# Three VectorE operations in another order in the mixing loop of a hybrid decoder step

**Trace summary.** One profiled execution on the slowest core, in us unless ns is written; L12 is line 12 of the kernel. 1 busy time (PEld: TensorE's weight loads), 2 busy tenths in 40 slices (PEclk: granted clock), 3 DMA queues, 4 the chain that ended last, 5 costly groups with the idle time before them and its releaser, 6 DMA issues. The chain is left out here.

```text
span 1269.2 us, 23749 instructions
## 1 busy us (share of the span) xinstructions
PE 1170.7 (92%) x8831; PEld 926.5 (73%) x8831; DVE 783.1 (62%) x1391; ACT 591.9 (47%) x1066; POOL 198.2 (16%) x272
## 2 busy tenths in 40 slices
PE   7999999998789999999999867899999999989996
PEld 4659999996577787787787645677766666756775
DVE  3324455465876866857757355777767677745564
ACT  3321322421735345344344123777777667764332
POOL 1000000002131121120211102133222222210000
PEclk9999999998889999999999978999999999999998
DMA  6312337427122031130220178399999999952652
GB/s 220 102 39 68 100 99 195 123 95 228 29 74 74 31 103 47 57 103 7 96 87 2 51 284 341 144 354 371 377 378 366 373 366 365 359 185 95 218 176 80
DMA packets 92563, 217.75 MB, mean 172 GB/s; under 512 B 15043, under 2 KB 57755, under 8 KB 79438
## 3 DMA queue, kind: packets, MB, share of 16 engines
q1 hardware_dynamic: 74686, 174.04, 39.2%
q10 hardware_dynamic: 8320, 26.07, 5.6%
q0 software_dynamic: 9504, 16.93, 3.5%
HBM read 186.74 MB, written 47.81 MB: 185 GB/s over the span
## 5 line engine op out<-in xcount | busy, mean ns | idle before, releaser
L2004 DVE SCALAR_TENSOR_TENSOR expert_parts<-expert_weights,lasting,expert_parts 128x512 fp32r<-128x512 f32 x264 | 181.7, 749 | 47.1 <-ACT expert_parts L1996 32.8
L854 PE MATMUL psum<-split_parts 128*128 128x344 f32 x1224 | 197.9, 323 | 0.8 <-ACT project L656 0.8
L854 PEld LDWEIGHTS psum<-split_parts 128*128 128x128 f32 x1224 | 195.4, 190 | 1.8 <-issue 1.4
L1948 PE MATMUL psum<-expert_parts,row_parts 128*128 128x512 f32 x792 | 192.1, 399 | 4.3 <-DVE row_parts L1977 4.1
L1996 ACT ACTIVATE expert_parts<-expert_weights,lasting 128x512 fp32r<-128x512 f32 x264 | 172.9, 713 | 28.8 <-DMA expert_weights<-in_w_up 16.7
L1948 PEld LDWEIGHTS psum<-expert_parts,row_parts 128*128 128x128 f32 x792 | 148.4, 191 | 35.2 <-DVE row_parts L1977 4.3
L1966 PE MATMUL psum<-expert_weights,experts 128*128 128x512 f32 x264 | 119.2, 594 | 5.6 <-DMA expert_weights<-in_w_down 4.1
L1667 PEld LDWEIGHTS psum<-mix 64*64 64x64 f32 x2560 | 85.7, 136 | 36.9 <-issue 35.3
L1667 PE MATMUL psum<-mix 64*64 64x64 f32 x2560 | 96.9, 223 | 16.9 <-DVE mix L1237 5.7
L1966 PEld LDWEIGHTS psum<-expert_weights,experts 128*128 128x128 f32 x264 | 49.5, 189 | 57.3 <-issue 48.2
L1081 POOL TENSOR_TENSOR mix<-mix,lasting 128x8 f32<-128x8 f32 (+2 forms) x33 | 44.9, 1371 | 283.5 <-DVE mix L1185 214.1
(11 more groups left out here) (415 smaller groups left out, 1862.0 us busy)
## 6 DMA issues: line engine op xcount, KB each, us to landing
expert_weights<-in_w_gate SPq DMA_DIRECT2D x33, 1024.0 KB, 10.0
expert_weights<-in_w_up SPq DMA_DIRECT2D x33, 1024.0 KB, 22.2
expert_weights<-in_w_down SPq DMA_DIRECT2D x33, 1024.0 KB, 16.2
project<-in_w_in SPq DMA_DIRECT2D x17, 512.0 KB, 5.0
expert_weights<-ye_d SPq DMA_DIRECT2D x16, 512.0 KB, 6.5
conv_out_d<-project ACTq DMA_DIRECT2D x12, 512.0 KB, 3.1
mix<-conv_out_d SPq DMA_DIRECT2D x8, 768.0 KB, 7.5
cached<-in_x_prompt SPq DMA_DIRECT2D x8, 512.0 KB, 3.9
```

The costliest lines, as they stand in the source:

```text
L854: mm = nc.tensor.matmul(thirds(u)[:, b], w[:, u, k, :], x[:, k, b * TB:(b + 1) * TB], start=(i == 0 and k == 0), stop=(i == 2 and k == KD ...
L1948: mm = nc.tensor.matmul(bank(2 + s.v), x[s.v][:, k, :], w[:, k], start=(k == 0 and i == 0), stop=(k == KD - 1 and i == 2))
L2004: mm = nc.vector.scalar_tensor_tensor(wguL[:, k].rearrange("p (i n) -> p i n", i=2), wgu[s.u][:, :, k], g_ffn[:, k:k + 1], wguH[:, k].bitc ...
```

**Timings so far.**

| | before |
|---|---|
| time, median of 3 runs | 1279.39 us (1278.06 to 1279.65) |
| the profiled execution's own time | 1271.18 us |
| its span | 1269.2 us |
| granted clock, mean | 0.972 |
| TensorE matmul busy | 1170.7 us (92%) |
| VectorE busy | 783.1 us (62%) |
| ScalarE busy | 591.9 us (47%) |
| window 340 to 660 us (most of the mixing loop): TensorE, VectorE, ScalarE busy | 297.62, 228.52, 146.26 of 320 us, granted clock 0.99 |
| one tile, 474.64 to 487.91 us: TensorE, VectorE busy | 10.89, 12.77 of 13.27 us |

**Reference program.**

```
def sink_softmax(s, sink, mask):
    s = jnp.where(mask, s, -jnp.inf)
    m = jnp.maximum(jnp.max(s, axis=-1, keepdims=True), sink)
    p = jnp.exp(s - m)
    return p / (jnp.sum(p, axis=-1, keepdims=True) + jnp.exp(sink - m))
...
    sol = lax.linalg.triangular_solve(eye + A, rhs, left_side=True, lower=True, unit_diagonal=True)
    u, w = sol[..., :dv], sol[..., dv:]
...
    def step(S, inp):
        u_c, w_c, qk_c, qg_c, kd_c, gl_c = inp
        v_new = u_c - jnp.einsum('bhcd,bhde->bhce', w_c, S)
        o = jnp.einsum('bhcd,bhde->bhce', qg_c, S) + jnp.einsum('bhcj,bhje->bhce', qk_c, v_new)
        S = S * gl_c[..., None, None] + jnp.einsum('bhcd,bhce->bhde', kd_c, v_new)
        return S, o
...
    o = rmsnorm(o, dn_norm) * jax.nn.silu(dz.reshape(B, L, DN_HEADS, DN_DV).astype(jnp.float32))
...
    h = h + jnp.concatenate([o_att, o_dn], axis=-1) @ w_out
```

**Patch.** VectorE's list of one tile is reordered in three places. `state(t - 1)` goes ahead of `gated(t - 1)`. `low_delta(t - 1)` goes ahead of `largest(t, 1)`. The scaled values `vtok` go behind `fill(t, 3)`. Nothing else is changed, and the first tile has only the third of these.

```
@@ -1334,8 +1334,8 @@
                     fill(t, 0)
                     if not first:
+                        state(t - 1)
                         gated(t - 1)
-                        state(t - 1)
                     largest(t, 0)
                     fill(t, 1)
                     if not first:
@@ -1348,13 +1348,13 @@
                     fill(t, 2)
                     if first:
                         lows((0,))
+                    if not first:
+                        low_delta(t - 1)
                     largest(t, 1)
+                    fill(t, 3)
                     v.wait_ge(S("vraw"), t + 1)
                     v.wait_ge(S("v_kab"), t + 1)
                     V.tensor_tensor(vtok, vraw, bc(kab, HD), ALU.mult).then_inc(S("vtok"), 1)
-                    if not first:
-                        low_delta(t - 1)
-                    fill(t, 3)
                     denominators(t, 0)
                     v.wait_ge(S("egam"), t + 1)
                     v.wait_ge(S("kS_ps"), t + 1)
```

**Effect.** Run time went down by 0.83%.

The changed kernel takes 1268.07 us (median of 4 runs, 1266.22 to 1270.4) beside 1278.72 us of the kernel before (4 runs, 1277.9 to 1279.65): a ratio of 0.9917, 95% interval 0.9899 to 0.9936.

What follows compares the result with a forecast made beforehand. TensorE was taken as nearly always busy in the mixing loop, with short waits for VectorE. Seven tiles at 0.75 us, nothing for the state: 1279.4 - 5.2 = 1274.2 us, range 1271.5 to 1278.0.

Steps and rivals of the forecast that it cites:

- The wait for the low part: TensorE's 0.75 us wait before the state products (L1759) in each of seven mixing-loop tiles: claimed to go wholly, 5.2 us.
- The state's sum first: State's sum ahead of output squares: TensorE's 0.6 us wait a tile in the first level shrinks, but gain is nothing.
- The scaled values behind the fourth fill: VectorE's scaled values moved behind the fourth fill: that fill starts 0.4 us earlier; the values are needed late in the tile.
- The later second largest and its exponentials: Second largest scores end 0.7 us later, exponentials too; claimed needed only by transposes near the tile's end.
- 7 x 0.75 = 5.2 us: Total gain over seven mixing-loop tiles: 0.75 us each from the low part's wait, nothing for the state.

Runs made afterwards that it cites:

- third trace of the kernel before: The kernel before, nothing changed, run and traced once more: one time, 1278.99 us, span 1277.1 us.

**Why the prediction was wrong.**

The direction was right, and so was the wait that goes; the size was half of what came, since the effect on TensorE's clock was left out. Main cause of the measured 10.65 us: TensorE no longer stands still before the state products (L1759). With the low part's move alone, which removes that wait, the kernel took 1268.86 us beside 1278.96 us. The wait is worth 0.82 us in each of seven tiles directly, 5.7 us, and without it TensorE's granted clock is higher too, which the forecast did not count.

- **The wait for the low part is removed: right, slightly undersized.** The forecast took the 0.75 us that the trace shows. With this move alone the tile fell from 49.44 to 48.62 us, 0.82 us: in the changed kernel L1759 starts at 490.48, 0.07 us ahead of the end of level 3 at 490.55. The move brought 10.1 us, nearly all of the gain. The low part ended 1.5 us ahead of the end of level 3, as forecast.
- **The state's sum first brings nothing: nearly right for the tile, wrong for the time.** VectorE's list up to the next fills is as long as before, and TensorE waits for the masked scores instead (a new wait of 0.21 us before the transposes of the gated output, and 0.27 instead of 0.17 us before level 3). The tile fell by 0.13 us alone (49.31 us) and by 0.10 to 0.12 us on top of the other moves (48.50 against 48.60 and 48.62). But alone it made the kernel 4.4 us faster (1274.58 us, ratio 0.9966, 0.9948 to 0.9984), not 0.9 us. Its traced execution had one tile at lowered clock where two traces of the kernel before had two, and the timed runs had a mean clock of 0.9679 beside 0.9650, though the wait before the state products stayed. So the clock may answer to the other short waits too; that the 3.5 us beyond the 0.9 us are all clock was not shown. On top of the others the medians differ by 0.6 us (1266.70 and 1267.33), within their spread.
- **The scaled values behind the fourth fill: right, no cost and no gain** (48.60 us with it, 48.62 us without; 1267.33 and 1268.86 us). In the changed kernel the fourth fill starts 0.66 us earlier in its tile, where 0.4 us had been forecast.
- **The later second largest and its exponentials stay off the path: right.** They came 0.5 us later in the tile (0.7 us forecast), and TensorE has no wait for them in the changed kernel.
- **The step that failed is the sum, "7 x 0.75 = 5.2 us": it takes every matmul's duration as fixed.** The trace it rested on was an execution of 1271 us, in which six tiles were all at full clock, while the timed runs had a median of 1279 us. That gap of 8 us stood on the page and was not asked about. Two later traces of the kernel before, both 1279 us, have a first tile of 57.7 us instead of 53.1 us, which the change hardly shortens (56.6 us), and each have two tiles of 51.0 us instead of 49.4 us, which the change removes. In these tiles the granted clock fell from 1.00 to 0.50 2.2 to 2.4 us behind the end of the 0.75 us wait, and in one of them the projections took 0.63 us a matmul instead of 0.39 us from 446.9 to 450.3 us. The six traces of kernels without that idle wait have no such tile.
- **That idling counts, and not the order of work alone, shows when the wait is filled:** three useless matmuls put into the wait of the kernel before, nothing else changed, left the tile at 49.45 us and brought 1274.08 us beside 1278.89 us (ratio 0.9963, 0.9943 to 0.9984) at a mean clock of 0.9690 beside 0.9652. The one trace of it has no tile of 51 us; since one of three traces of the kernel before has none either, the link from the timed gain to these tiles rests on few traces. Of the 6.9 us between its trace and the third trace of the kernel before, the six tiles gave 2.9 us; 2.6 us lay behind the mixing loop's last state products, where nothing was changed. Six such matmuls, too long for the wait, lengthened each tile by 0.73 us, and the time still stayed at that of the kernel before (1277.67 and 1277.92 us).

The Trainium skill, page "TensorE: Matmul & The Clock Gate", Part 1, says that the array's clock is gated to one of two rates, 1.2 or 2.4 GHz, by how busy the engine has been lately. The granted clock of 0.50 from 446.9 to 450.3 us, and of 1.00 before and behind, agrees with the two rates. The same page (A second HAM failure mode) tells of a kernel whose frequent very short idle times between groups of matmuls made the clock swing; the lowered tiles, and the higher clock of the timed runs with the filled wait, agree with it.

The account between the changed kernel (span 1264.6 us) and the third trace of the kernel before (1277.1 us), 12.5 us: up to the first L1759 338.24 - 336.72 = 1.5 us; the first tile 57.74 - 56.64 = 1.1 us; six tiles 299.68 - 290.87 = 8.8 us, of which 2 x 1.58 = 3.2 us are the lowered tiles and 5.65 us the shorter ones; behind the last L1759 581.44 - 580.37 = 1.1 us. So the removed waits are 6.6 us, the lowered tiles 3.2 us, and 2.6 us are spread over the stretches before and behind. The stretch up to the first L1759, where the change does nothing, took 336 to 340 us in the traces, so two single executions differ by a few us there by chance.

What stays open: why the first tile took 53.1 us in one execution (granted clock 0.94) and 56.6 to 58.5 us in all others (0.85); why the clock falls in some tiles and not in their neighbours with the same waits; whether one wait or TensorE's idle time as a whole counts, as no run filled another wait alone; why the stretch behind the last L1759 took 577.9 and 578.8 us with idle matmuls and 580.4 to 583.6 us in all other traces; and those last 2.6 us. The mean clock of a whole execution is too coarse for it: the third trace of the kernel before has 0.968 in spite of its two lowered tiles, as much as the changed kernel.

**What to carry to other kernels.**

Where TensorE is busy nearly all the time, a wait of under 1 us can cost more than its own length: here waits of 0.75 us were followed, in some tiles, by a stretch at half the clock. Remove such waits first, and if one can't be removed, try a few useless matmuls that just fit into it: three of them gave 4.8 of 1279 us here, and six, which did not fit, gave nothing. Before a forecast, compare the profiled execution's own time with the timed median; a trace that is 0.6% faster than the median leaves something out, and the granted clock from tile to tile is the first place to look.

**What the runs showed of the hardware that was not expected.**

- More work made the kernel faster: 21 extra matmuls over the loop, 0.94 us for three of them by their records, and 4.8 us less in all.
- The granted clock falls behind the wait and not in it: 0.75 us of standing still up to 444.75 us, 2.15 us of matmuls at clock 1.00, then 0.50 from 446.9 to 450.3 us while TensorE is busy throughout. The tile is 1.57 us longer for it, twice the wait.
- An f32 matmul of 128x128 by 128 appears as two records and takes 0.27 us in a row of six (1.60 us), where 0.12 us had been expected.
